# Dealing the modulation rows, their weight pieces and their sums out otherwise over the first block

### What does this kernel compute?

```python
def first_block(x, ...):                      # 256 tokens, width 1024
    u = rms_norm(x, norm_g)
    proj = u @ w_in                           # 1024 x 5656, float32
    q, k, v, z_att, f, z_ssd, xbc, dt, x_lru, z_lru = split(proj)
    y_att = fox_attention(q, k, v, log_f) * silu(z_att)
    y_ssd = ssd_mixer(xbc, dt, z_ssd)         # convolution, chunked scan, gated norm
    y_lru = rglru_mixer(x_lru) * silu(z_lru)
    return x + concat(y_att, y_ssd, y_lru) @ w_out

def decoder_layer(x, c, ...):                 # two of these
    mod = silu(c) @ w_ada + b_ada             # c: (1, 1024), w_ada: (1024, 6144)
    shift1, scale1, gate1, shift2, scale2, gate2 = split(mod, 6)
    ...
```

### What does the change do?

It moves no work to another engine and changes no sum's order. It changes where in VectorE's program the 96 rows are done (six before the last convolution, one instead of two per head pair of the scan, other counts in attention and behind it), behind which slab each of the 48 pieces is issued (ADA_BEHIND, counted by slab), and at which tile or output step TensorE sums and turns. The first piece waits for one tile instead of eight.

```diff
--- before.py
+++ after.py
@@ -184,7 +184,7 @@
 RING_SLABS = 11
 ADA_SLOTS, ADA_COLS, ADA_ROWS = 3, 1024, 2
 N_ADA = LAYERS * 6 * D // ADA_COLS
-ADA_BEHIND = (0, 0, 0, 3, 0, 3, 6, 5, 4, 5, 5, 5, 5, 5, 2)
+ADA_BEHIND = (0, 0, 3, 0, 0, 3, 2, 4, 7, 5, 4, 6, 4, 4, 6)
 ROW_F, ROWS = 32, P
 
 
@@ -211,10 +211,13 @@
 
 
 
-ADA_AT = (19, 21, 23, 26, 30, 33, 36, 39, 41)
+ADA_AT = (18, 21, 23, 26, 29, 32, 36, 39, 41)
 ADA_STEPS = {t: [("sum", g)] for g, t in enumerate(ADA_AT)}
 ADA_STEPS |= {t + 1: [("turn", g)] for g, t in enumerate(ADA_AT)}
-LATE_STEPS = [[], [], [("sum", 9)], [("turn", 9)]] + 8 * [[]] + [[("sum", 10)], [("turn", 10)]] + 4 * [[]] + [[("sum", 11)], [("turn", 11)]] + 4 * [[]]
+LATE_AT = ((5, 6), (16, 19), (22, 23))
+LATE_STEPS = [[] for _ in range(3 * ND)]
+for _g, (_s, _t) in enumerate(LATE_AT):
+    LATE_STEPS[_s], LATE_STEPS[_t] = [("sum", len(ADA_AT) + _g)], [("turn", len(ADA_AT) + _g)]
 ada_steps = lambda t: ADA_STEPS[t] if t in ADA_STEPS else []
 
 FIRST_SIGNALS = (
@@ -373,7 +376,7 @@
             first = sum(ADA_BEHIND[:s])
             for p in range(first, first + ADA_BEHIND[s]):
                 if p == 0:
-                    sp.wait_ge(sem.tile_done, 8)
+                    sp.wait_ge(sem.tile_done, 1)
                 if p >= ADA_SLOTS:
                     sp.wait_ge(sem.ada_step, ADA_ROWS * (p - ADA_SLOTS + 1))
                 sp.dma_start(k.ada_ring[:, p % ADA_SLOTS, :, :], pieces[p]).then_inc(sem.ada_loaded[p % ADA_SLOTS], 16)
@@ -695,6 +698,7 @@
         nc.vector.tensor_tensor(k.cb[:, :, :], k.ps[:, 6, :].rearrange("p (n c) -> p n c", n=4), causal, ALU.mult).then_inc(sem.cb_copied, 1)
         dve.wait_ge(sem.b_turned, 1)
         nc.vector.tensor_copy(k.b_tok[:, :, :], k.ps[:, 5, 0:X_G * P].rearrange("p (g c) -> p g c", g=X_G)).then_inc(sem.b_copied, 1)
+        f.scale(dve, 6)
         conv(4, T_X + 4, 32)
 
         def by_token(out, b, bank, n):
@@ -803,7 +807,7 @@
                                     own, ALU.min).then_inc(sem.floored, 1)
 
         floor(0)
-        f.scale(dve, 4)
+        f.scale(dve, 10)
         dve.wait_ge(sem.off_done, 1)
         dve.wait_ge(sem.grow_done, 2)
         nc.vector.tensor_tensor(k.y_off[:, :, :], k.ps[:, 4:6, :].rearrange("p b (j c) -> p (b j) c", c=P), k.grow[:, :, :], ALU.mult
@@ -818,7 +822,7 @@
             dve.wait_ge(sem.exps_done, r + 1)
             pair = k.cb[:, r // 4 * NT:r // 4 * NT + NT, :].rearrange("p (o c) l -> p o c l", o=1).broadcast_to([P, 2, NT, P])
             nc.vector.tensor_tensor(lm[:, r % 2, :, :, :], lm[:, r % 2, :, :, :], pair, ALU.mult).then_inc(sem.masked, 1)
-            f.scale(dve, 4 + 2 * (r + 1))
+            f.scale(dve, 10 + r + 1)
             dve.wait_ge(sem.y_done, r + 1)
             dve.wait_ge(sem.off_added, 2)
             nc.vector.tensor_tensor(xc[:, r, :], xc[:, r, :], k.ps[:, y_bank[r % 2], 0:S], ALU.add).then_inc(sem.y_stored, 1)
@@ -827,7 +831,7 @@
             dve.wait_ge(sem.z_silu, g + 1)
             dve.wait_ge(sem.y_stored, N_X)
             nc.vector.tensor_tensor(z[:, gs, :], z[:, gs, :], xc[:, gs, :], ALU.mult).then_inc(sem.gated, 1)
-        f.scale(dve, 34)
+        f.scale(dve, 32)
         for g in range(X_G):
             dve.wait_ge(sem.ssd_rstd, g + 1)
             for j in range(4 * g, 4 * g + 4):
@@ -838,7 +842,7 @@
 
 
 FORGET_WIDE = 12
-QK_AT = 42
+QK_AT = 48
 SPANS = ((0, 0, P), (1, P, 3 * P))
 
 
@@ -983,7 +987,7 @@
                                                   k.total[:, j, :, t:t + 1].broadcast_to([P, 2, b - a]), ALU.mult)
                 ins.then_inc(sem.scaled, 1)
                 lru_taps(k, f, dve, j)
-            f.scale(dve, 52 + (j + 1) * 5)
+            f.scale(dve, (56, 60, 64, 68, 76, 80)[j])
 
 
 def lru_taps(k, f, dve, i):
@@ -1111,7 +1115,7 @@
         log1p_steps(nc, step, sp, e, w1, w2)
         step(nc.vector.scalar_tensor_tensor(rate, rate, 0.0, sp, ALU.max, ALU.add))
         step(nc.vector.tensor_scalar(rate, rate, 8.0, None, ALU.mult))
-        f.scale(dve, 86)
+        f.scale(dve, 84)
         dve.wait_ge(sem.z_att_silu, 1)
         dve.wait_ge(sem.out_copied, N_A)
         nc.vector.tensor_tensor(mix[:, 0:N_A, :], mix[:, 0:N_A, :], k.z_att[:, :, :], ALU.mult).then_inc(sem.att_ready, 1)
@@ -1121,7 +1125,7 @@
         ins.then_inc(sem.rate_done, 1)
         dve.wait_ge(sem.sigmoids, 6)
         step(nc.vector.tensor_tensor(gate[:, :, :], gate[:, :, :], xc[:, :, :], ALU.mult))
-        f.scale(dve, 91)
+        f.scale(dve, 88)
         dve.wait_ge(sem.a_done, 1)
         step(nc.vector.tensor_scalar(r[:, :, :], t[:, :, :], 1.0, None, ALU.add))
         step(nc.vector.reciprocal(r[:, :, :], r[:, :, :]))
```

### What does the profiler show before the change?

One profiled execution on the slowest core, in us unless ns is written; L12 is line 12 of the kernel. 1 busy time (PEld: TensorE's weight loads), 2 busy tenths in 40 slices (PEclk: granted clock), 3 DMA queues, 4 the chain that ended last, 5 costly groups with the idle time before them and its releaser, 6 DMA issues.

```text
span 1963.1 us, 24328 instructions
## 1 busy us (share of the span) xinstructions
PE 1630.3 (83%) x10843; PEld 1104.7 (56%) x10843; DVE 531.9 (27%) x1049; ACT 318.3 (16%) x630; POOL 17.5 (1%) x25
## 2 busy tenths in 40 slices
PE   7999899999999996665666599999999866665666
PEld 6776678887888852222222177878888322221223
DVE  4887972644111120000000037131022100000002
ACT  2432312322200020000000042221011100000001
POOL 0010000000000000000000000000000000000000
PEclk9999899999999998878888899999999988787888
DMA  7798954313359379999999952134773999999996
GB/s 274 268 392 328 346 214 161 130 45 104 133 202 388 137 317 429 431 433 427 434 429 431 422 195 87 45 129 172 285 293 150 406 429 434 428 431 433 429 429 284
DMA packets 90364, 585.72 MB, mean 298 GB/s; under 512 B 12248, under 2 KB 15120, under 8 KB 69648
## 3 DMA queue, kind: packets, MB, share of 16 engines
q1 hardware_dynamic: 87664, 580.30, 72.8%
q10 hardware_dynamic: 2592, 3.81, 0.6%
HBM read 583.01 MB, written 1.08 MB: 298 GB/s over the span
## 4 chain that ended last, share of the span: by engine, by line
PE 47%; DMA 33%; DVE 3%; ACT 1%; issue 0%; SPq 0%
DMA expert_halves<-in_w_exp_down 18%; PE ps L1335 13%; DMA expert_halves<-in_w_exp_up 11%; PE ps L2215 8%; PE ps L2576 8%; DMA expert_halves<-in_w_exp_gate 4%; PE ps L2228 4%; PE ps L2253 3%; PE ps L2596 1%; PE ps L1338 1%; PE ps L2562 1%; PE ps L1585 1%; PE ps L1832 0%; DVE base_products L2000 0%; DVE gram L1955 0%; PE ps L1842 0%
## 5 line engine op out<-in xcount | busy, mean ns | idle before, releaser
L2576 PE MATMUL ps<-expert_halves,gathered 128*32 128x512 f32 x2048 | 308.0, 759 | 201.1 <-DMA expert_halves<-in_w_exp_up 125.2
L2576 PEld LDWEIGHTS ps<-expert_halves,gathered 128*32 128x32 f32 x2048 | 74.9, 134 | 424.3 <-issue 193.2
L1335 PE MATMUL ps<-h,ring 128*128 128x256 f32 x1216 | 274.4, 382 | 0.0
L1335 PEld LDWEIGHTS ps<-h,ring 128*128 128x128 f32 x1216 | 227.8, 190 | 37.0 <-issue 4.5
L2712 DVE TENSOR_TENSOR gate_up_rows<-gate_up_rows,ps 128x512 f32<-128x512 f32 x16 | 11.0, 688 | 735.9 <-PE ps L2576 735.9
L2576 PE MATMUL ps<-expert_halves,gate_up_turned 128*32 128x512 f32 x1024 | 144.4, 715 | 78.4 <-DMA expert_halves<-in_w_exp_down 70.5
L2215 PE MATMUL ps<-h,ring 128*128 128x256 f32 x768 | 166.7, 379 | 0.0
L2215 PEld LDWEIGHTS ps<-h,ring 128*128 128x128 f32 x768 | 145.9, 190 | 19.8
L268 PE MATMUL ps<-u,ring 128*128 128x256 f32 x640 | 146.3, 383 | 0.8 <-ACT xbc_raw L358 0.8
L2576 PEld LDWEIGHTS ps<-expert_halves,gate_up_turned 128*32 128x32 f32 x1024 | 34.9, 128 | 175.4 <-issue 84.2
L268 PEld LDWEIGHTS ps<-u,ring 128*128 128x128 f32 x640 | 119.5, 190 | 22.1 <-issue 4.2
(11 more groups left out here) (472 smaller groups left out, 1455.1 us busy)
## 6 DMA issues: line engine op xcount, KB each, us to landing
expert_halves<-in_w_exp_gate SPq DMA_DIRECT2D x30, 4096.0 KB, 43.1
expert_halves<-in_w_exp_up SPq DMA_DIRECT2D x30, 4096.0 KB, 43.1
expert_halves<-in_w_exp_down SPq DMA_DIRECT2D x26, 4096.0 KB, 43.3
ring<-in_w_in SPq DMA_DIRECT2D x31, 2048.0 KB, 9.0
ada_ring<-in_w_ada SPq DMA_DIRECT2D x48, 1024.0 KB, 7.3
ring<-in_w_gate SPq DMA_DIRECT2D x12, 2048.0 KB, 7.9
expert_halves<-in_w_exp_down SPq DMA_DIRECT2D x8, 2048.0 KB, 9.5
ring<-in_w_branch SPq DMA_DIRECT2D x6, 2048.0 KB, 7.6
```

What stands on the lines that cost most here:

```text
L1335: ins = nc.tensor.matmul(k.ps[:, IN_BANK[t], 0:S], slab[:, j, c:c + w], k.h[:, j, :], start=j == 0, stop=j == ND - 1)
L2576: ins = nc.tensor.matmul(k.ps[r, bank, :], left[:, at + j, r], rows[:, i, :], start=at + j == 0, stop=last and j == 3)
```

### How fast was the old version?

| | before |
|---|---|
| time, median of 3 | 1968.52 us (1965.6 to 1969.34) |
| the profiled execution | 1964.88 us, span 1963.1 us |
| PE busy | 1630.3 us (83%) |
| VectorE (DVE) busy | 531.9 us (27%) |
| ScalarE (ACT) busy | 318.3 us (16%) |
| modulation rows on VectorE, 84 of the 96 | 111.1 us, mean 1322 ns |
| granted clock of TensorE, mean | 0.921 |

### Did it help?

Change in run time: +3.0%.

The changed kernel takes 2027.35 us (median of 4 runs, 2025.31 to 2029.06) against 1968.93 us before: ratio 1.0298, 95% interval 1.0285 to 1.0311. That is 58.4 us slower.

The account below looks back on a forecast made before the run. TensorE was taken as the bound in the first block and again in the later phases. Stalls of 37 us, less some 8 of gain, plus a few late waits, lose about 31 us: 2000 us, range 1984 to 2012.

Parts of the forecast that it names:

- at pair 7: Scan: row 16, wanted in pair 6, stands behind slab 7, which waits for tile 20; TensorE idles 9 to 10 us.
- five stalls of TensorE: First block: rows wait behind late slabs, so TensorE idles at three head pairs and two tiles, 37 us in all.
- ahead of head pair 0 of the scan: Before the scan's first pair: rows 6 and 7, wanted at about 79, stand behind slab 5; TensorE idles about 5 us.
- at pair 3: Scan: row 12, wanted in pair 2, stands behind slab 6, issued after tile 16; TensorE idles 5 us.
- at the sum of tile 26: First block: row 24, needed for this sum, stands behind slab 8; TensorE idles 9 us.
- at the sum of tile 29: First block: row 38, needed for this sum, stands behind slab 9; TensorE idles 8 us.
- The time from a slab's issue to the first row behind it: SyncE's queue to VectorE: 12.5 us in the trace before, taken as 9 to 10 us with an emptier queue.
- the later phases: Behind the five stalls: bound by TensorE again, so most of the 37 us of idle time stays.
- 8 of gain: One row less per head pair ends most of 6.7 us mask waits, part of 8.8 us turns; some 8 us.
- a few late waits: Added to the stalls after taking off the gain; no place or size of their own given.

### Why the prediction had the direction right and the size too small

**The main cause.** The change takes 58 us more because it stands pieces of the modulation weights (1 MB, two of VectorE's rows each) behind slabs of projection weights (2 MB) that are issued too late for those rows. SyncE issues both from one program in order; a slab first waits until TensorE has finished a certain tile (an output block of the projection), and its 2 MB go ahead of the piece. VectorE then stands still for its row, and TensorE for VectorE. In the first block of the changed kernel VectorE waited 82.9 us for pieces (47.0 and 35.9), before it 9.9. With each slab's pieces issued ahead of the slab and all else as changed, the kernel took 1955.7 us against 2027.4, and against 1966.9 for the kernel before. With the old table alone put back in the changed kernel it took 1971.9 us. With the new table alone, rows and sums as before, it took 2032.0 us, though partly through other stalls: the two at pair 7 of the scan and tile 26 (12.8 and 11.6 us) are common to both, and others come behind attention and in the output projection (8.4, 10.1 and 8.4). So the loss needs two things together: the new table, which deals pieces to later slabs, and pieces that go out behind their slab. The new deal does no harm by itself, and over the block the DMA had time to spare; only inside a stall, with slab and piece just issued, was it busy throughout. That the wait for the tile weighs more than the 2 MB is an estimate; no run parts them.

**The mechanism was forecast, and the places.** The prediction named five stalls of TensorE. Forecast and measured, in us: ahead of head pair 0 of the scan, 5 and 5.2; at pair 3, 5 and 5.6; at pair 7, 9 to 10 and 12.1; at the sum of tile 26, 9 and 11.8; at the sum of tile 29, 8 and 9.5. Together 37 and 44.2. The time from a slab's issue to the first row behind it was taken as 9 to 10 us and measured 10.2 to 10.6 at four of the five. At pair 0 it was 12.7, and the stall came out right partly by luck: the slab, taken as issued at 75.40 us as in the kernel before, went out at 70.26, and the two errors nearly cancel. What was short elsewhere was the rest of the path: at pair 7 it goes on through a row (0.75 us), an addition (0.42) and a mask (0.69), and at tile 26 all eight rows of the sum came behind the piece, from 167.74 to 178.3 us. The Trainium skill, page "DMA: Bandwidth & Descriptors", section "Queues, rings and completion order", says that an engine of the DMA consumes the descriptors of a ring in order. By that rule the landing of a 1 MB piece behind a 2 MB slab is reported after the slab's data, and the trace agrees: the slab issued at 124.46 took 7.8 us to land, and the piece's row started at 134.78, 10.3 us behind the issue.

**The steps that failed: the later phases, and TensorE's clock.** The prediction added 37 us of stalls, took off 8 of gain and put on a few late waits: 31, and so 2000 us where 2027.4 were measured. The same terms as measured in the first block, in us:

| term | forecast | measured |
|---|---|---|
| the five stalls | 37 | 44.2 |
| a sixth stall, in attention | none | 9.5 |
| gain at short waits for masks and turns | 8 | 8.2 |
| other late waits for sums, net | about 2 | 0.9 |
| TensorE's work at a lower clock | none | 16.6 more busy |

The waits come to 46.4 us (45.4 by the idle time of the block, 80.2 less 34.8), and with the 16.6 to the 62.0 us by which the block grew. The layers behind it took 1.6 less.

The sixth stall is the step that failed in the forecast of waits. The prediction put the later phases down as bound by TensorE. But piece 24 stood behind the slab that goes out after tile 32, at 219.17 us, and its row was wanted at once, ahead of attention's first maxima; the row started at 229.33, ScalarE waited for the maxima until 235.22 and copied the sum only behind them, and TensorE stood for 9.5 us at the turn. The count that gave the first five stalls would have given this one. The gain, on the other hand, was sized well: the scan's short waits for masks (6.7 us before) vanished, since the three waits left of that kind are the long ones (5.2, 5.6 and 12.1), and the turns gave back 1.5 (7.3 us apart from the 9.5, where 8.8 stood before).

**What was left out: the clock, whose price stays partly open.** TensorE's busy time in the first block grew by 16.6 us for the same matmuls. Behind each of the six stalls the granted clock was at its lower level, 1.2 instead of 2.4 GHz, or between the two on average (0.50 to 0.68; 0.61 over the 6.8 us behind the stall at pair 7), and a tile took 5.81 us instead of 3.72. The prediction had no term for it. The Trainium skill, page "TensorE: Matmul & The Clock Gate", section "What's actually happening", says that the clock is gated to half by how busy TensorE has been; the trace agrees, 0.65 in the 12 us without a matmul and 1.00 in the 10 us before. But a sum of busy time is no price. With the stalls filled with matmuls that nobody reads, the clock was 1.00 from 160 to 215 us and TensorE's own matmuls in the first block took about 8.9 us less (332.9 busy, of which 45.0 filler, against 296.8). Its time idle or filling grew by the same 8.9, and the kernel took 2026.9 us against 2027.4. So about half of the 16.6 us cost nothing here: work done faster was followed by as much longer waits. Of these 8.9 us, 3.7 lie in the six stalls, which with filler came to about 57 us instead of 54, and about 3 more in a wait of the scan and in two of attention. What the other half of the 16.6 costs was not tried.

**Stalls don't add up one by one.** With one piece moved a slab earlier, the stall of 12.1 us at pair 7 was gone and 6.4 of it came back at tile 23, whose rows came with the pieces left behind that slab; the time fell by 5 us (2022.2). All pieces of one slab share one release, so freeing one gave less than half of its stall.

**The rows' places.** They were forecast as the source of a gain. With only rows and sums as changed, the kernel took 1973.7 us, 0.29% over the kernel before (interval 0.18 to 0.41%), since rows 6 and 12 are wanted earlier than pieces 3 and 6 come: TensorE stood 9.8 and 6.45 us for them. With pieces ahead of slabs, the change's rows, sums and table together are 0.55% faster than the kernel before (interval 0.39 to 0.72%). How much of that gain is the rows' and how much the order's was not tried: the old deal with pieces ahead of slabs was not run.

### What carries over to other kernels?

Where one queue issues two streams in a fixed order, write down for each transfer what the queue must have waited for when it goes out, and compare that with who wants it: a transfer that stands behind a wait for work that itself needs the transfer soon pays for everything ahead of it. Put the small, urgent stream ahead of the large one's wait: SyncE waiting for a free ring place cost little here, SyncE waiting for a tile with a wanted piece behind it cost TensorE 5 to 12 us each of six times. Carry the count to the last stage, not only through the ones the change seems to be about, and follow the path behind the landing to the engine that stands.

### What did the runs show of the hardware?

Matmuls that filled long waits and kept TensorE's granted clock up (0.95 instead of 0.90 over the first block, 1.00 from 160 to 215 us) bought nothing in the kernel's time (2026.9 against 2027.4 us), though the tile behind the stall at tile 26 took 3.72 us instead of 5.42. I had expected 9 to 14 us. TensorE's own work was 8.9 us shorter in the first block, and its other time 8.9 us longer.
